# A projection stage whose small mixed products are placed between the tiles of an earlier loop

## The chip, the cores and the metric

The kernel runs on one core of a Trainium2 chip. What is compared is the device time of one execution in microseconds (us), as the median of several runs. The engines are called TensorE (PE in the profile, PEld for its weight loads), VectorE (DVE), ScalarE (ACT), GpSimd (POOL) and SyncE (SP, which here only starts transfers). Each engine works through its own list of instructions in order and waits at semaphores for the others.

## What is computed

One layer of a mixed model over 2048 prompt tokens and 8 sequences of 16 sample tokens, 2176 rows of width 1024 (17 tiles of 128). The change touches only the "loras" of the token mixer. In the reference they are:

```
h = rmsnorm(x, norm_mix_w) * (1 + sc1) + sh1
dh = shift_right(h, h_prev) - h
xw, xa, xg = h + dh * mu[0], h + dh * mu[1], h + dh * mu[2]
w_pre = rw_w0 + tanh(xw @ rw_w1) @ rw_w2
a     = sigmoid(rw_a0 + (xa @ rw_a1) @ rw_a2)
g     = sigmoid(xg @ rw_g1) @ rw_g2
```

`rw_w1` and `rw_a1` are 1024 by 64, `rw_g1` is 1024 by 128. The rest of the layer (two recurrences, an output product, routed experts) is the same before and after.

## The kernel before

The first part of the kernel, `project`, has three stages in a row.

**The tile loop** (m = 0 to 16). For each tile of 128 tokens ACT and DVE normalise the rows, PE turns them (`turn`, L432), ACT and DVE write the turned rows scaled and shifted into `hT` (`keep_h`, L606 and L794), PE multiplies them with one 512-column block of `w_in` (`i_columns`, 16 matrix instructions at L444), ACT copies the result out (`keep_i`, L614). Behind each tile but the first PE also does one eighth of a modulation product (`late_modulation`, L415), whose weights POOL loads two buffers ahead (L274). POOL loads the loras' first weights (`lora_w`, L271) in the middle of that list, at n = 8.

**The lora stage.** There are 40 steps, n = 8 g + k: g is one of four groups of 512 tokens or the last one of 128, k one of eight slices of the width. For a step, ACT writes three scaled copies of a slice of `hT` into one of three buffers `mixed` (`scale_h`, L639), DVE adds the shifted slice to each (`mix_h`, L838), and PE multiplies them into two PSUM banks (`lora`, L487 and L488). ACT may refill a buffer when PE has used it (`mixed_used`). After a group ACT squashes the banks into `te` (`keep_lora`, L647 to L649) and PE makes four gate tiles from it (`gate`, L497), which ACT copies into one of two `stage` buffers (`keep_gate`, L656) from which SP stores them (L364). The groups use two pairs of banks in turn. On PE a group's four gates stand behind steps 5 and 6 of the next group; on ACT its four copies stand behind `scale_h` of step 7, and ahead of `scale_h` of the group after that. A second thing hangs on DVE's list: `keep_mod(2)` (L774, L778) behind the first mix.

**The pair loop**: 20 passes of larger products (`gemm`, L523 to L554) with their vector work. It begins on PE when all gates are copied and `te` is complete (L513 to L516). POOL loads its weights, `wt` (L277) and five blocks `wc` (L282), as soon as the tile loop is over.

PE's list sets the order around the change: all tiles, then a transpose of the last tokens (L476), then all 40 steps with the gates between them, then the pairs. ACT's and DVE's lists follow the same order.

Of the kernel before, what the change touches and what calls it, by code (L numbers as in the profile page):

```python
# [130 lines left out]
def project(nc, t, bonus, ends, normed, held, early):  # L131

    names = []
    with ExitStack() as ctx:
# [5 lines left out]
        def ev(name):  # L140

            if name not in sems:
                sems[name] = sem_of(nc, names, "pj_" + name)
            return sems[name]
# [4 lines left out]
        NG = 5  # L149
        PAIRS = 4 * NG  # L150
        LORA_GROUPS = SEQ // 512


        hT = normed
        hT_pad = sb("hT_pad", [128, KD, NSEQ, DEC + 1])
# [96 lines left out]
        def column(name, c):  # L252

            k = PRM[name] + c
            return prm[:, k:k + 1]

        block = ctx.enter_context(nc.Block())

        @block.gpsimd
        def _(eng):  # L260
            w_in = t["w_in"][0].rearrange("(k p) n -> p k n", p=128)
            eng.memset(one[:, :], 1.0)
            eng.memset(cT[:, :, :], 0.0).then_inc(ev("cT_cleared"), 1)
            eng.wait_ge(ev("ada_seen"), 1)
            eng.dma_start(wt[:, :, :], w_in[:, :, COL_I:COL_I + 512]).then_inc(ev("wt_in"), 16)
            for n in range(2 * KD):
                k, r = n % KD, 1 + n // KD
                if n == KD:
                    for j, name in enumerate(("rw_w1", "rw_a1", "rw_g1")):
                        c0, cn = 64 * j, 64 if j < 2 else 128  # L270
                        eng.dma_start(lora_w[:, :, c0:c0 + cn], t[name][0].rearrange("(k p) n -> p k n", p=128)).then_inc(ev("lora_in"), 16)  # L271
                if n >= 2:
                    eng.wait_ge(ev("ada_used"), n - 1)
                eng.dma_start(ada[:, n % 2, :], t["w_ada"][0, 128 * k:128 * k + 128, 2048 * r:2048 * r + 2048]).then_inc(ev(f"ada_in{n % 2}"), 16)  # L274
            eng.wait_ge(ev("ada_used"), 2 * KD)
            eng.wait_ge(ev("i_done"), NT)
            eng.dma_start(wt[:, :, :], w_in[:, :, COL_G:COL_G + 512]).then_inc(ev("wt_in"), 16)  # L277
            for c in range(4):
                for j, c0 in enumerate((COL_R, COL_K, COL_V, COL_Q, COL_F)):
                    if c:  # L280
                        eng.wait_ge(ev(("r_made", "k_made", "v_made", "q_made", "f_made")[j]), NG * c)
                    eng.dma_start(wc[:, j, :, :], w_in[:, :, c0 + 128 * c:c0 + 128 * c + 128]).then_inc(ev(f"wc_in{j}"), 16)  # L282
            eng.wait_ge(ev("late_in"), 96)
            for m in late:
                eng.wait_ge(ev("late_gated"), m - late[0] + 1)
                eng.tensor_tensor(late_rows(m), late_rows(m), norm_row[:, :], ALU.mult).then_inc(ev("gs_ready"), 1)
# [118 lines left out]
        def _(eng):  # L405
# [41 lines left out]
            def late_modulation(n):  # L447
# [5 lines left out]
                eng.wait_ge(ev(f"ada_in{n % 2}"), 16 * (n // 2 + 1))  # L453
                modulation(1 + n // KD, n % KD, ada[:, n % 2, :])

            turn(0)
            eng.wait_ge(ev("mod_done"), 1)
            for q in range(4):
# [2 lines left out]
            for m in range(NT):  # L461
                if m + 1 < NT:
                    turn(m + 1)
                i_columns(m)
                if m == 1:
                    eng.wait_ge(ev("prm_in"), 128)
                    eng.transpose(P[6][:, 0:N_PRM], prm_rows[:, :], ident[0:N_PRM, 0:N_PRM])
                    for k in range(KD):
                        ins = eng.transpose(P[6][:, 64 + 8 * k:72 + 8 * k], shift_rows[:, 128 * k:128 * k + 128], ident[0:8, 0:8])
                    ins.then_inc(ev("prm_turned"), 1)  # L470
                if m:
                    late_modulation(m - 1)
# [3 lines left out]
                ins = eng.transpose(P[k // 4][0:1 + NSEQ, 128 * (k % 4):128 * (k % 4) + 128], hT[:, k, SEQ:T + 1:DEC], ident[:, :])  # L476
            ins.then_inc(ev("ends_turned"), 1)

            def lora(g, k):

                n, w = KD * g + k, 512 if g < LORA_GROUPS else 128
                eng.wait_ge(ev("mixed_ready"), n + 1)
                if k == 0 and g >= 2:
                    eng.wait_ge(ev("lora_read"), g - 1)
                low, high = (P[5], P[6]) if g % 2 == 0 else (P[7], P[4])
                for j in range(2):
                    eng.matmul(low[64 * j:64 * j + 64, 0:w], lora_w[:, k, 64 * j:64 * j + 64], mixed[:, n % 3, j, 0:w], start=(k == 0), stop=(k == KD - 1))  # L487
                eng.matmul(high[:, 0:w], lora_w[:, k, 128:256], mixed[:, n % 3, 2, 0:w], start=(k == 0), stop=(k == KD - 1)).then_inc(ev("mixed_used"), 1)  # L488

            def gate(m):  # L490

                if m == 0:
# [4 lines left out]
                ins = eng.matmul(P[2 + m % 2][:, :], te[:, 1, 128 * m:128 * m + 128], fg2[:, :], start=True, stop=True)  # L497
                ins.then_inc(ev("gate_made"), 1)

            eng.wait_ge(ev("lora_in"), 48)  # L500
            for g in range(LORA_GROUPS + 1):
                if g == 1:
                    eng.wait_ge(ev("mod_read"), 3)
                for k in range(KD):
                    lora(g, k)
                    if g and k in (5, 6):
                        if k == 5:
                            eng.wait_ge(ev("lora_read"), g)
                        for q in range(2 * (k - 5), 2 * (k - 5) + 2):
                            gate(4 * g - 4 + q)  # L510
            eng.wait_ge(ev("lora_read"), LORA_GROUPS + 1)
            gate(PT)
            eng.wait_ge(ev("lora_kept"), NG)  # L513
            eng.wait_ge(ev("ends_kept"), 2)
            eng.wait_ge(ev("mod_read"), 3)
            eng.wait_ge(ev("gate_kept"), NT)  # L516
# [65 lines left out]
        def _(eng):  # L582
# [30 lines left out]
                    eng.wait_ge(ev(f"stage_out{m % 2}"), 16 * (m // 2))  # L613
                eng.copy(stage[:, m % 2, :], P[2 + m % 2][:, :]).then_inc(ev("i_kept"), 1)  # L614

            norm(0)
            norm(1)
            for m in range(NT):
                if m < PT:
                    keep_h(m)  # L620
                if m + 2 < NT:
                    norm(m + 2)
                if m:
                    keep_i(m - 1)
            keep_i(NT - 1)
            eng.wait_ge(ev("ends_turned"), 1)
            eng.copy(ends_rows[0:1 + NSEQ, 0:512], P[0][0:1 + NSEQ, :]).then_inc(ev("ends_kept"), 1)
            eng.copy(ends_rows[0:1 + NSEQ, 512:1024], P[1][0:1 + NSEQ, :]).then_inc(ev("ends_kept"), 1)

            def scale_h(g, k):  # L630

                n, w = KD * g + k, 512 if g < LORA_GROUPS else 128
                if n >= 3:
                    eng.wait_ge(ev("mixed_used"), n - 2)
                else:
# [6 lines left out]
            def keep_lora(g):  # L642

                eng.wait_ge(ev("mixed_used"), KD * g + KD)
                w, k0 = 512 if g < LORA_GROUPS else 128, 512 * g
                low, high = (P[5], P[6]) if g % 2 == 0 else (P[7], P[4])
                eng.activation(te[0:64, 0, k0:k0 + w], low[0:64, 0:w], ACT.Sigmoid, scale=2.0)  # L647
                eng.copy(te[64:128, 0, k0:k0 + w], low[64:128, 0:w])
                eng.activation(te[:, 1, k0:k0 + w], high[:, 0:w], ACT.Sigmoid).then_inc(ev("lora_read"), 1)  # L649

            def keep_gate(m):

# [2 lines left out]
                eng.wait_ge(ev(f"stage_out{p}"), 16 * (len(range(p, NT, 2)) + len(range((NT + p) % 2, m, 2))))  # L655
                eng.copy(stage[:, p, :], P[2 + m % 2][:, :]).then_inc(ev("gate_kept"), 1)  # L656

            for g in range(LORA_GROUPS + 1):
                for k in range(KD):
                    scale_h(g, k)  # L660
                    if g and k == 2:
                        keep_lora(g - 1)
                    if g and k == 7:
                        for q in range(4):
                            keep_gate(4 * g - 4 + q)
            keep_lora(LORA_GROUPS)
            keep_gate(PT)

# [70 lines left out]
        def _(eng):  # L739
# [49 lines left out]
            def keep_h(m):  # L789
# [7 lines left out]
                for a in range(2):  # L797
# [6 lines left out]
                    ins = eng.tensor_copy(hT_pad[:, 4 * a:4 * a + 4, :, 1:], dst)  # L804
                    ins.then_inc(ev(("hT_dve", "hT_act")[a]), 1)

            norm(0)
            norm(1)
            keep_mod(0)
# [4 lines left out]
            for m in range(NT):  # L814
# [9 lines left out]
                    eng.wait_ge(ev("prm_kept"), 1)  # L824
                if m == KD + 1:
                    keep_mod(1)

            def mix_h(g, k):

                n = KD * g + k  # L830
                eng.wait_ge(ev("mixed_scaled"), n + 1)
                for j in range(3):
                    p = PRM["mu_lora"] + KD * j + k
                    if g < LORA_GROUPS:
                        out, before = mixed[:, n % 3, j, :], hT[:, k, 512 * g:512 * g + 512]
                    else:
                        out, before = by_stream(mixed[:, n % 3, j, 0:128]), hT_pad[:, k, :, 0:DEC]
                    ins = eng.scalar_tensor_tensor(out, before, prm[:, p:p + 1], out, ALU.mult, ALU.add)  # L838
                ins.then_inc(ev("mixed_ready"), 1)

            def keep_lora(g):

                w, k0 = 512 if g < LORA_GROUPS else 128, 512 * g
                eng.wait_ge(ev("lora_read"), g + 1)
                eng.tensor_scalar(te[0:64, 0, k0:k0 + w], te[0:64, 0, k0:k0 + w], 2.0, -1.0, ALU.mult, ALU.add).then_inc(ev("lora_kept"), 1)

            for g in range(LORA_GROUPS + 1):
                for k in range(KD):
                    mix_h(g, k)
                    if g == 0 and k == 0:  # L850
                        keep_mod(2)
                    if g and k == 4:
                        keep_lora(g - 1)
            keep_lora(LORA_GROUPS)

            def keep_bonus(n, c, g):

# [2014 lines left out]
```

## Time and profile before

| | |
|---|---|
| median of 3 runs | 3002.2 us |
| lowest and highest | 2997.6, 3004.9 us |
| span of the profiled execution | 3002.4 us |
| PE busy | 2798.6 us, 93% |
| DVE busy | 1423.0 us, 47% |
| ACT busy | 888.2 us, 30% |
| POOL busy | 416.7 us, 14% |

The profiled execution's span, from its first to its last instruction, is the only time that its profile gives. Times in the rows below are us from the start of that span. In a timeline a row is a run of equal instructions: start, length, engine, line, operation, what it writes and reads, how many, and in brackets how long the engine had been idle before it and what ended that. A pipelined run can overlap the next row by a fraction of a us. In a table of stretches each engine has its busy time, and PEclk is the clock that TensorE was granted as a share of its full 2.4 GHz (0.50 is 1.2 GHz).

### The profile page before, as it was taken

Reading aid. Unit: us, or ns where it says so; the run is one execution under the profiler, and the core shown is the slowest. Engines: PE = TensorE matmul, PEld = TensorE weight load, DVE = VectorE, ACT = ScalarE, POOL = GpSimd, SP = SyncE. Lnnn points to the kernel's source line nnn. Section 1 sums busy time; section 2 is a strip of 40 time slices with the busy share of each in tenths; the row PEclk is TensorE's granted clock in tenths of the full one; section 3 lists DMA queues with packets and bytes.
Section 4 is the critical chain, followed back from the end, with each engine's and each line's share of the span. In section 5 each row is a group of like instructions: output and inputs, shape, how many; then the busy total and the mean of one; then the engine's idle time right before and its main releaser. Section 6 shows DMA issues by size and latency. Waiting matters only on the chain. (4 is left out here: it accounts for less than half of the span.)

```text
span 3002.4 us, 81057 instructions
## 1 busy us (share of the span) xinstructions
PE 2798.6 (93%) x33765; PEld 1640.7 (55%) x33766; DVE 1423.0 (47%) x3553; ACT 888.2 (30%) x1898; POOL 416.7 (14%) x633
## 2 busy tenths in 40 slices
PE   6998999999999989999998799958999999999988
PEld 3432445455454557887787455524555555555543
DVE  3246356555566647777777344561222222222218
ACT  2347244344344434444444122210000000000006
POOL 0000000000000001121123000003222222222223
PEclk8999999999999989999999799979999999999999
DMA  8641124223232396556553785555896588768858
GB/s 296 217 142 43 50 86 136 74 106 119 99 127 107 119 252 162 161 156 183 160 151 90 242 295 196 218 202 183 302 336 252 202 303 310 282 247 297 293 198 341
DMA packets 377451, 580.55 MB, mean 193 GB/s; under 512 B 56526, under 2 KB 240774, under 8 KB 374184
## 3 DMA queue, kind: packets, MB, share of 16 engines
q1 hardware_dynamic: 327176, 486.12, 47.2%
q0 software_dynamic: 18832, 70.53, 6.7%
q10 hardware_dynamic: 31248, 21.08, 2.4%
q8 instruction: 150, 2.46, 0.3%
q14 instruction: 45, 0.37, 0.0%
HBM read 412.03 MB, written 165.60 MB: 192 GB/s over the span
## 5 line engine op out<-in xcount | busy, mean ns | idle before, releaser
L523 PE MATMUL pj_P<-normed,pj_wc 128*128 128x448 f32 (+2 forms) x1600 | 594.8, 519 | 0.9 <-ACT pj_stage L656 0.9
L2714 PE MATMUL moe_PG<-wgu,moe_xT 128*32 128x256 f32 x9600 | 550.7, 381 | 0.0
L523 PEld LDWEIGHTS pj_P<-normed,pj_wc 128*128 128x128 f32 x1600 | 295.8, 190 | 259.5 <-issue 243.6
L2714 PEld LDWEIGHTS moe_PG<-wgu,moe_xT 128*32 128x32 f32 x9600 | 297.0, 110 | 206.6 <-issue 26.8
L2544 DVE TENSOR_TENSOR moe_sg<-moe_sg,moe_PG 128x128 f32<-128x128 f32 x150 | 43.1, 288 | 556.0 <-ACT moe_sg L2593 556.0
L2725 PE MATMUL moe_PTY<-wd,moe_hT 128*32 128x256 f32 x4800 | 286.5, 379 | 0.6 <-DVE moe_hT L2549 0.6
L2593 ACT ACTIVATE moe_sg<-moe_PG 128x128 f32<-128x128 f32 x150 | 41.8, 278 | 793.3 <-PE moe_PG L2714 793.3
L2132 PE MATMUL merge_PO<-merge_w,merge_mT 128*128 128x512 f32 x544 | 240.0, 599 | 0.6 <-ACT merge_mT L2178 0.6
L2725 PEld LDWEIGHTS moe_PTY<-wd,moe_hT 128*32 128x32 f32 x4800 | 155.9, 110 | 103.5 <-DVE moe_y L2537 0.7
L2132 PEld LDWEIGHTS merge_PO<-merge_w,merge_mT 128*128 128x128 f32 x544 | 102.7, 191 | 125.1 <-issue 124.4
L2636 POOL DMA_INDIRECT moe_xg<-scratch_h,moe_row x154 | 149.9, 974 | 125.7 <-POOL moe_xc L2649 114.9
L2649 POOL COPY moe_xc<-moe_xg 128x256 f32<-128x256 f32 x152 | 60.8, 400 | 508.1 <-PE moe_PTY L2700 508.1
L2537 DVE COPY moe_y<-moe_PTY 128x256 f32<-128x256 f32 x151 | 64.1, 424 | 129.8 <-PE moe_PTY L2725 129.8
L444 PE MATMUL pj_P<-pj_wt,normed 128*128 128x512 f32 x272 | 120.2, 595 | 0.0
L282 POOL DMA_DIRECT2D pj_wc<-in_w_in x20 | 17.6, 883 | 676.5 <-PE pj_P L525 639.8
L554 PE MATMUL pj_P<-pj_wt,normed 128*128 128x512 f32 x208 | 92.7, 599 | 0.0
L1808 DVE COPY_PREDICATED re_Y<-re_const,re_P 128x256 f32<-128x256 uint32 x166 | 64.4, 440 | 55.8 <-PE re_P L1339 52.8
L677 ACT ACTIVATE pj_rk<-pj_P,pj_keep_mu 128x448 f32<-128x448 f32 (+1 forms) x60 | 35.6, 602 | 184.1 <-DVEq L950 91.5
L838 DVE SCALAR_TENSOR_TENSOR pj_hk<-normed,pj_prm,pj_hk 128x512 f32<-128x512 f32 x96 | 65.5, 744 | 39.6 <-ACT pj_hk L639 39.3
L908 DVE SCALAR_TENSOR_TENSOR pj_lf<-pj_P,pj_z 128x448 f32<-128x448 f32 (+1 forms) x20 | 12.2, 611 | 151.2 <-ACT pj_z L715 151.2
L444 PEld LDWEIGHTS pj_P<-pj_wt,normed 128*128 128x128 f32 x272 | 50.7, 192 | 58.0 <-issue 58.0
L2246 DVE TENSOR_TENSOR merge_x<-merge_PO,merge_maps 128x1024 f32<-128x1024 f32 x17 | 20.8, 1225 | 124.6 <-PE merge_PO L2132 124.6
(434 smaller groups left out, 4231.6 us busy)
## 6 DMA issues: line engine op xcount, KB each, us to landing
wgu<-in_w_gate SPq DMA_DIRECT2D x32, 2048.0 KB
wgu<-in_w_up SPq DMA_DIRECT2D x32, 2048.0 KB
wd<-in_w_down SPq DMA_DIRECT2D x32, 2048.0 KB
scratch_y_rows<-merge_zeros SPq DMA_DIRECT2D x51, 512.0 KB, 4.8
scratch_hk<-pj_hk SPq DMA_DIRECT2D x16, 1344.0 KB, 5.8
normed<-scratch_hk SPq DMA_DIRECT2D x32, 640.0 KB, 7.9
re_hkf<-scratch_hk SPq DMA_DIRECT2D x32, 640.0 KB
scratch_y_rows<-moe_y ACTq DMA_DIRECT2D x604, 32.0 KB
```

The lines of the kernel that those rows point to most:

```text
L444: ins = eng.matmul(P[2 + m % 2][:, :], hT_cols(m)[:, k, :], wt[:, k, :], start=(k == 0), stop=(k == KD - 1))
L523: ins = eng.matmul(bank[:, 0:wp], wc[:, j, k, :], hT[:, k, k0:k0 + wp], start=(k == 0), stop=(k == KD - 1), skip_group_check=True)
L554: ins = eng.matmul(PQ[:, :], rows[:, k, :], wt[:, k, :], start=(k == 0), stop=(k == KD - 1))
L838: ins = eng.scalar_tensor_tensor(out, before, prm[:, p:p + 1], out, ALU.mult, ALU.add)
L1808: eng.copy_predicated(every_other(Y[lv - 1], g), level_mask(C_LEVEL_T, lv).bitcast(U32).unsqueeze(1).to_broadcast([128, 4, CH]), heads(src ...
L2132: ins = eng.matmul(PO[:, half, :], mT[:, n % 2, k, :], w[:, k, 512 * half:512 * half + 512], start=(k == 0), stop=(k == KD - 1))
L2537: eng.tensor_copy(y[p][:, :], PY[:, :]).then_inc(ev("y_kept"), 1)
L2544: eng.tensor_tensor(sg[:, :], sg[:, :], PG[:, 0, 0:128], ALU.mult).then_inc(ev("silu_made"), 1)
L2636: eng.indirect_dma_start(xg[p][:, :], None, t["h2"].rearrange("t (q c) -> (t q) c", q=4), bass.IndirectOffsetOnAxis(ap=row[:, p:p + 1], ax ...
L2649: eng.tensor_copy(xc[:, :], xg[p][:, :]).then_inc(ev("x_moved"), 1)
L2714: ins = eng.matmul(PG[32 * q:32 * q + 32, 0, 0:256].rearrange("p (a b) -> p a b", a=2), x_rows, wgu[p][:, :, k, 128 * q:128 * q + 128], st ...
L2725: ins = eng.matmul(PY[32 * n:32 * n + 32, :], hT[:, 32 * k:32 * k + 32], wd[p][:, k, 256 * n:256 * n + 256], start=(k == 0), stop=(k == KE ...
```

## The change

The 40 steps are numbered through. From the fifth tile on (m = 4), each tile's products are followed on PE by two lora steps, n = 2(m-4) and the next, and ACT's and DVE's lists get the two scalings and mixes at the end of their work for the tile. That places steps 0 to 25 in the tile loop; steps 26 to 39 stay behind it. In the loop only one pair of banks is free (P5, P6), so every group waits for `lora_read` of the one before. In the tile loop ACT copies the first three groups' banks raw into `te`; after step 27's scaling it squashes all 1536 columns in two wide instructions (`squash_early`). The gates of the first 12 tiles follow three each behind steps 28 to 31, the next four one each behind steps 36 to 39, on PE and on ACT alike. `lora_w` is loaded at n = 2 of POOL's list and no longer at n = 8, and the first block of `wc` goes ahead of `wt`.

```diff
@@ gpsimd
-                if n == KD:
+                if n == 2:
                     for j, name in enumerate(("rw_w1", "rw_a1", "rw_g1")):
...
-            eng.dma_start(wt[:, :, :], w_in[:, :, COL_G:COL_G + 512]).then_inc(ev("wt_in"), 16)
             for c in range(4):
                 for j, c0 in enumerate((COL_R, COL_K, COL_V, COL_Q, COL_F)):
+                    if c == 0 and j == 1:
+                        eng.dma_start(wt[:, :, :], w_in[:, :, COL_G:COL_G + 512]).then_inc(ev("wt_in"), 16)
@@ names (EARLY_GROUPS = 3, EARLY = 1536, N_LORA = 40, FIRST_LATE = 26)
+        def lora_steps(m):
+            return range(2 * (m - 4), 2 * (m - 4) + 2) if m >= 4 else ()
+        def lora_banks(g):
+            return (P[5], P[6]) if g < LORA_GROUPS else (P[7], P[4])
+        def lora_gates(n):
+            if FIRST_LATE + 2 <= n < KD * LORA_GROUPS:
+                return range(3 * (n - FIRST_LATE - 2), 3 * (n - FIRST_LATE - 2) + 3)
+            return range(12 + n - (N_LORA - 4), 13 + n - (N_LORA - 4)) if n >= N_LORA - 4 else ()
@@ tensor
                 i_columns(m)
+                if m == 4:
+                    eng.wait_ge(ev("lora_in"), 48)
+                for n in lora_steps(m):
+                    lora(n)
...
+            for n in range(FIRST_LATE, N_LORA):
+                lora(n)
+                for m in lora_gates(n):
+                    if m == 0:
+                        eng.wait_ge(ev("lora_squashed"), 1)
+                    if m == 12:
+                        eng.wait_ge(ev("lora_read"), LORA_GROUPS)
+                    gate(m)
             eng.wait_ge(ev("lora_read"), LORA_GROUPS + 1)
             gate(PT)
@@ scalar
+            def keep_lora(g):
+                eng.wait_ge(ev("mixed_used"), KD * g + KD)
...
+                if g < EARLY_GROUPS:
+                    eng.copy(te[:, 0, k0:k0 + w], low[:, 0:w])
+                    eng.copy(te[:, 1, k0:k0 + w], high[:, 0:w]).then_inc(ev("lora_read"), 1)
+                else:
+                    eng.activation(te[0:64, 0, k0:k0 + w], low[0:64, 0:w], ACT.Sigmoid, scale=2.0)
+                    eng.copy(te[64:128, 0, k0:k0 + w], low[64:128, 0:w])
+                    eng.activation(te[:, 1, k0:k0 + w], high[:, 0:w], ACT.Sigmoid).then_inc(ev("lora_read"), 1)
+            def squash_early():
+                eng.wait_ge(ev("lora_read"), EARLY_GROUPS)
+                eng.activation(te[:, 1, 0:EARLY], te[:, 1, 0:EARLY], ACT.Sigmoid)
+                eng.activation(te[0:64, 0, 0:EARLY], te[0:64, 0, 0:EARLY], ACT.Sigmoid, scale=2.0).then_inc(ev("lora_squashed"), 1)
...
                 if m:
                     keep_i(m - 1)
+                for n in lora_steps(m):
+                    scale_h(n)
+                if m >= 8 and m % 4 == 0:
+                    keep_lora(m // 4 - 2)
             keep_i(NT - 1)
...
+            for n in range(FIRST_LATE, N_LORA):
+                scale_h(n)
+                if n == FIRST_LATE + 1:
+                    squash_early()
+                if n == KD * LORA_GROUPS + 1:
+                    keep_lora(LORA_GROUPS - 1)
+                for m in lora_gates(n):
+                    keep_gate(m)
             keep_lora(LORA_GROUPS)
             keep_gate(PT)
@@ vector
                 if m == KD + 1:
                     keep_mod(1)
+                for n in lora_steps(m):
+                    mix_h(n)
+            for n in range(FIRST_LATE, N_LORA):
+                mix_h(n)
+                if n == FIRST_LATE:
+                    keep_mod(2)
+                if n == FIRST_LATE + 3:
+                    keep_lora("lora_squashed", 1, 0, EARLY)
+                if n == KD * LORA_GROUPS + 3:
+                    keep_lora("lora_read", LORA_GROUPS, EARLY, SEQ)
+            keep_lora("lora_read", LORA_GROUPS + 1, SEQ, T)
```

## Rows read from the trace of the kernel before

**Rows 1.** Table of stretches, the whole lora stage
```profile
192.50:309.40 116.90, 99.09 (x276) 28.28 (x275) 74.95 (x127) 88.02 (x155) 4.67 (x6) 0.90 0.23 78
```
**Rows 2.** Waits of PE in the lora stage: engine, line, releaser: us, times, longest
```profile
PE pj_P L487 <- DVE pj_hk L838: 15.9, 9, 5.2
```
**Rows 3.** Timeline of PE: a step begins and the next, two gates, a small step
```profile
208.82 1.08 PE L487 MATMUL pj_P<-pj_hk,pj_rk 128*64 128x512 f32 x4
...
210.88 1.08 PE L487 MATMUL pj_P<-pj_hk,pj_rk 128*64 128x512 f32 x4
...
258.65 1.88 PE L497 MATMUL pj_P<-pj_fg,pj_te 128*128 128x512 f32 x4
260.46 1.08 PE L487 MATMUL pj_P<-pj_hk,pj_rk 128*64 128x512 f32 x4
...
293.50 0.44 PE L487 MATMUL pj_P<-pj_hk,pj_rk 128*64 128x128 f32 x4
...
294.38 0.44 PE L487 MATMUL pj_P<-pj_hk,pj_rk 128*64 128x128 f32 x4
```
**Rows 4.** Timeline of PE: one tile of the loop to the next, and the loop's end
```profile
157.70 7.03 PE L444 MATMUL pj_P<-pj_wt,normed 128*128 128x512 f32 x16
...
166.59 7.03 PE L444 MATMUL pj_P<-pj_wt,normed 128*128 128x512 f32 x16
...
191.49 1.05 PE L476 MATMUL pj_P<-held_ident,normed 128*9 128x128 f32 x8
197.74 1.97 PE L487 MATMUL pj_P<-pj_hk,pj_rk 128*64 128x512 f32 x4 [5.20 <-DVE pj_hk L838]
```
**Rows 5.** Timeline of ACT in the tile loop
```profile
155.88 0.59 ACT L614 COPY pj_stage<-pj_P 128x512 f32<-128x512 f32 x1 [3.67 <-PE pj_P L444]
```
**Rows 6.** Timeline of PE: the wait for the next group's first step
```profile
244.37 1.95 PE L487 MATMUL pj_P<-pj_hk,pj_rk 128*64 128x512 f32 x4 [2.57 <-DVE pj_hk L838]
```
**Rows 7.** Timeline of ACT and of DVE over the same stretch
```profile
239.77 0.59 ACT L656 COPY pj_stage<-pj_P 128x512 f32<-128x512 f32 x1 [0.27 <-PE pj_P L497]
240.25 5.63 ACT L639 ACTIVATE pj_hk<-normed,pj_keep_mu 128x512 f32<-128x512 f32 x9
...
242.24 6.05 DVE L838 SCALAR_TENSOR_TENSOR pj_hk<-normed,pj_prm,pj_hk 128x512 f32<-128x512 f32 x9 [5.97 <-ACT pj_hk L639]
```
**Rows 8.** Timeline of ACT: the first scalings, the table, the small scalings
```profile
193.54 5.62 ACT L639 ACTIVATE pj_hk<-normed,pj_keep_mu 128x512 f32<-128x512 f32 x9
...
219.24 1.28 ACT L647 ACT_TABLE_LOAD   x1
...
290.68 2.73 ACT L639 ACTIVATE pj_hk<-normed,pj_keep_mu 128x128 f32<-128x128 f32 x9
```
**Rows 9.** Timeline of ACT: gate copies with a store to wait for
```profile
303.18 0.59 ACT L656 COPY pj_stage<-pj_P 128x512 f32<-128x512 f32 x1 [0.57 <-PE pj_P L497]
...
305.87 0.59 ACT L656 COPY pj_stage<-pj_P 128x512 f32<-128x512 f32 x1 [0.45 <-DMA scratch_tm<-pj_stage]
```
**Rows 10.** Timeline of PE: the last gate and the pair loop's start
```profile
307.36 1.13 PE L497 MATMUL pj_P<-pj_fg,pj_te 128*128 128x512 f32 x2 [0.92 <-ACT pj_te L649]
309.36 7.91 PE L523 MATMUL pj_P<-normed,pj_wc 128*128 128x448 f32 x16 [0.88 <-ACT pj_stage L656]
```
**Rows 11.** Table of stretches: clock with waits between, and behind single waits
```profile
21.00:40.00 19.00, 8.40 (x44) 2.80 (x36) 3.42 (x8) 1.41 (x5) 0.00 (x0) 0.63 1.02 382
197.50:203.50 6.00, 5.76 (x10) 1.12 (x10) 5.44 (x9) 3.41 (x6) 0.00 (x0) 0.50 1.03 329
244.30:248.30 4.00, 3.93 (x8) 0.97 (x10) 3.99 (x7) 3.36 (x7) 0.00 (x0) 0.57 0.00 0
```
**Rows 12.** Start of the kernel: ACT's wait for tile 4, PE's turn of it
```profile
52.57 1.06 ACT L594 ACTIVATE pj_rk<-pj_rk 128x1024 f32<-128x1024 f32 x1 [0.61 <-DMA pj_rk<-in_x_prompt]
...
67.88 1.09 PE L432 MATMUL pj_P<-held_ident,pj_rk 128*128 128x128 f32 x8
```
**Rows 13.** Timeline of POOL: the first load of the loras' weights
```profile
104.35 0.90 POOL L271 DMA_DIRECT2D pj_rk<-in_rw_w  x1
```

More of the change, by code:

```diff
@@ L151, in project @@
         LORA_GROUPS = SEQ // 512
+        EARLY_GROUPS = LORA_GROUPS - 1
+        EARLY = 512 * EARLY_GROUPS
+        N_LORA = KD * (LORA_GROUPS + 1)
+        FIRST_LATE = 2 * (NT - 4)
         hT = normed
@@ L454, in late_modulation, with lora @@
                 modulation(1 + n // KD, n % KD, ada[:, n % 2, :])
+            def lora(n):
+                g, k, w = n // KD, n % KD, 512 if n < KD * LORA_GROUPS else 128
+                eng.wait_ge(ev("mixed_ready"), n + 1)
+                if k == 0 and 0 < g < LORA_GROUPS:
+                    eng.wait_ge(ev("lora_read"), g)
+                if k == 0 and g == LORA_GROUPS:
+                    eng.wait_ge(ev("mod_read"), 3)
+                low, high = lora_banks(g)
+                for j in range(2):
+                    eng.matmul(low[64 * j:64 * j + 64, 0:w], lora_w[:, k, 64 * j:64 * j + 64], mixed[:, n % 3, j, 0:w], start=(k == 0), stop=(k == KD - 1))
+                eng.matmul(high[:, 0:w], lora_w[:, k, 128:256], mixed[:, n % 3, 2, 0:w], start=(k == 0), stop=(k == KD - 1)).then_inc(ev("mixed_used"), 1)
             turn(0)
@@ L477, in _ @@
             ins.then_inc(ev("ends_turned"), 1)
[L479 to L488, printed above, removed]
             def gate(m):
@@ L498, in gate @@
                 ins.then_inc(ev("gate_made"), 1)
[L500 to L510, printed above, removed]
+            for n in range(FIRST_LATE, N_LORA):
[6 more added lines that the diff above has]
+                    gate(m)
             eng.wait_ge(ev("lora_read"), LORA_GROUPS + 1)
             gate(PT)
-            eng.wait_ge(ev("lora_kept"), NG)
+            eng.wait_ge(ev("lora_kept"), 3)
             eng.wait_ge(ev("ends_kept"), 2)
@@ L614, in keep_i, with scale_h @@
                 eng.copy(stage[:, m % 2, :], P[2 + m % 2][:, :]).then_inc(ev("i_kept"), 1)
[L616 to L632, printed above, removed]
+            def scale_h(n):
+                g, k, w = n // KD, n % KD, 512 if n < KD * LORA_GROUPS else 128
                 if n >= 3:
@@ L645, in keep_lora @@
                 w, k0 = 512 if g < LORA_GROUPS else 128, 512 * g
[L646 to L649, printed above, removed]
+                low, high = lora_banks(g)
+                if g < EARLY_GROUPS:
[9 more added lines that the diff above has]
+                eng.activation(te[0:64, 0, 0:EARLY], te[0:64, 0, 0:EARLY], ACT.Sigmoid, scale=2.0).then_inc(ev("lora_squashed"), 1)
+            norm(0)
+            norm(1)
+            for m in range(NT):
+                if m < PT:
+                    keep_h(m)
+                if m + 2 < NT:
+                    norm(m + 2)
+                if m:
+                    keep_i(m - 1)
+                for n in lora_steps(m):
+                    scale_h(n)
+                if m >= 8 and m % 4 == 0:
+                    keep_lora(m // 4 - 2)
+            keep_i(NT - 1)
+            eng.wait_ge(ev("ends_turned"), 1)
+            eng.copy(ends_rows[0:1 + NSEQ, 0:512], P[0][0:1 + NSEQ, :]).then_inc(ev("ends_kept"), 1)
+            eng.copy(ends_rows[0:1 + NSEQ, 512:1024], P[1][0:1 + NSEQ, :]).then_inc(ev("ends_kept"), 1)
             def keep_gate(m):
@@ L656, in keep_gate @@
                 eng.copy(stage[:, p, :], P[2 + m % 2][:, :]).then_inc(ev("gate_kept"), 1)
[L658 to L665, printed above, removed]
+            for n in range(FIRST_LATE, N_LORA):
[6 more added lines that the diff above has]
+                    keep_gate(m)
             keep_lora(LORA_GROUPS)
@@ L805, in keep_h, with mix_h, keep_lora @@
                     ins.then_inc(ev(("hT_dve", "hT_act")[a]), 1)
+            def mix_h(n):
+                g, k = n // KD, n % KD
+                eng.wait_ge(ev("mixed_scaled"), n + 1)
+                for j in range(3):
+                    p = PRM["mu_lora"] + KD * j + k
+                    if g < LORA_GROUPS:
+                        out, before = mixed[:, n % 3, j, :], hT[:, k, 512 * g:512 * g + 512]
+                    else:
+                        out, before = by_stream(mixed[:, n % 3, j, 0:128]), hT_pad[:, k, :, 0:DEC]
+                    ins = eng.scalar_tensor_tensor(out, before, prm[:, p:p + 1], out, ALU.mult, ALU.add)
+                ins.then_inc(ev("mixed_ready"), 1)
+            def keep_lora(name, count, k0, k1):
+                eng.wait_ge(ev(name), count)
+                eng.tensor_scalar(te[0:64, 0, k0:k1], te[0:64, 0, k0:k1], 2.0, -1.0, ALU.mult, ALU.add).then_inc(ev("lora_kept"), 1)
             norm(0)
@@ L826, in _ @@
                     keep_mod(1)
[L828 to L854, printed above, removed]
+                for n in lora_steps(m):
[9 more added lines that the diff above has]
+            keep_lora("lora_read", LORA_GROUPS + 1, SEQ, T)
             def keep_bonus(n, c, g):
```

## Prediction

> **What bounds the kernel now.** I read the table of stretches first, then PE's timeline, its waits, and ACT's and DVE's timelines. In the tile loop PE is never idle: a tile follows the last in 166.59 - 157.70 = 8.89 us [rows 4], and ACT waits 3.67 us for PE ahead of one copy alone in every tile [rows 5]. From the end of the loop's last transpose, 191.49 + 1.05 = 192.54, to the first product of the pair loop at 309.36 [rows 4, 10] the lora stage takes 116.8 us. At full clock PE's work in it is 32 large steps of 210.88 - 208.82 = 2.06 us, 8 small ones of 294.38 - 293.50 = 0.88 us, and 17 gates of (260.46 - 258.65) / 2 = 0.91 us [rows 3]: 65.9 + 7.0 + 15.4 = 88.3 us. PE is idle for 15.9 us while DVE mixes [rows 2] and 0.92 + 0.88 us at the end [rows 10], 17.7 in all. The other 10.8 us are matrix work at the lower clock; the stretch's mean is 0.90 [rows 1]. So 28.5 us are there to be won, and no more. PE, idle in 17.7 of 116.8 us, is the bound of both stages; behind the stage the pair loop starts on PE at once, so what the stage gains or loses should reach the end of the kernel.
>
> **The steps in the tile loop.** 26 large steps move there: 26 x 2.06 = +53.6 us for PE. A tile from the fifth on takes 8.89 + 4.12 = 13.0 us. ACT gets two scalings of 5.62 / 3 = 1.87 us [rows 8] and DVE two mixes of 6.05 / 3 = 2.02 us [rows 7]. Count from the start of a tile's turn on PE: its first product ends near 8.0, ACT's copy of it (0.59 us, [rows 5]) at 8.9, the scalings for the next tile at 10.8 and 12.7, the mixes at 12.9 and 14.9, which is 1.9 us into the next tile, while PE asks for them 8.0 us into it. Every buffer is free by then: the second scaling wants the step that PE ends at 10.1. The raw copies of a group's banks (2 x 0.59 us) end 0.9 us into a tile, also before 8.0. So the loop hides all of ACT's and DVE's part, with 6 us to spare, and waiting costs nothing there; if the cover failed, each us late would cost 13 tiles one us each.
>
> **The steps behind the loop.** Here lies the point. On ACT's list `scale_h(29)` now stands behind `keep_gate(2)`, which waits for a gate that PE makes only after `lora(28)`. The same holds at each of steps 28 to 31 and 36 to 39. So three scaled buffers don't help: PE makes step and gates, ACT copies the last gate, only then scales the next step, DVE mixes it, and PE waits for all of that. The trace of before shows this chain once per group: the copy of the fourth gate starts at 239.77, scaling at 240.25, mixing at 242.24, and PE goes on at 244.37 [rows 6, 7], 4.60 us after the gate was there. PE was idle for only 2.57 of them since step 7 still lay between; after the change nothing does. There is a second wait in it: a third gate's copy takes the buffer of the first, whose store must have landed. In the rows a copy ends at 303.77 and the next one on its buffer starts at 305.87, 2.10 us later [rows 9]. The third gate is there 0.63 + 2.10 - 1.85 = 0.88 us too early.
>
> I write out the late part with t = 0 at the last transpose, at full clock but for the rows' own low stretch at its start:
> - Opening. Copies, scaling, mixing: step 26 at 5.2, as before [rows 4]. It and most of 27 at half clock, to 12.1, as in the old trace. ACT has two scalings done at 4.8, then the table load of 1.28 [rows 8] and two instructions of 1536 columns. No row has that width; 1024 columns take 1.06 [rows 12], so in proportion 1.6 us each (bounds: one 512-wide copy of 0.59 three times, 1.8, and 1.06). Done at 9.2, scaling 28 at 11.1, mix 13.2, step 28 at 13.4: the squash costs PE 1.3 us of waiting. The table was loaded in the old stage too.
> - Steps 28 to 31: work 2.06 + 3 x 0.91 = 4.78, then 0.04 + 0.88 + 4.60. That is 10.3 us a step, of which PE idles 5.5. Step 31 starts at 13.4 + 3 x 10.3 = 44.3 and its gates end at 49.1.
> - Steps 32 to 36: small scalings of 2.73 / 3 = 0.91 us [rows 8] with mixes of the same length. Step 32 at 52.5; ACT's three squashing instructions for the fourth group (1.8 us) come between; step 36 at 58.3, gate 12 ready at 60.1.
> - Steps 37 to 39: gate copy 0.59, scaling 0.91, mix 0.9, and 1.8 of work with 0.1 of hand-over: 4.3 us each; gate 15 at 73.0.
> - End: its copy, the last squashing (0.8), gate 16 with its copy as before [rows 10]: pair loop at 76.3.
>
> Against the old 116.8 that saves 40.5 us; the loop costs 53.6; **+13.1 us** at full clock.
>
> **The clock.** After a wait of 5.20 us the matrix work of 197.5 to 203.5 ran at 0.50, after one of 2.57 us that of 244.3 to 248.3 at 0.57 [rows 4, 6, 11]: 6.0 and 4.0 us of work, some 2.9 and 1.8 us lost. Where short work and waits alternate, from 21 to 40 us with PE busy in 8.40 of 19.0, the mean was 0.63 [rows 11]. After the change four waits of some 5.5 us (ahead of 29, 30, 31, 32) and four of 2.5 us stand in a row, with 4.8 and 1.8 us of work between. I take 2.5 us lost at each of three large starts (7.5), 1 at steps 32 and 33, 1.8 at each of 37, 38, 39 and 0.9 at the last gate: 15 us. Bounds: none lost, and all work from 28 to 31 at half (3 x 4.8, less the store's 0.88 that it hides, 12) with all small steps at half, 26. The trace holds both kinds and is nearer to the middle value, since each loss that it shows is 1.8 to 2.9.
>
> The Trainium skill (TensorE: Matmul & The Clock Gate, "HAM oscillation — how this bites in real kernels") says that a matmul loop which waits for its data in each turn starts every turn at the low clock. By that alone all of steps 29 to 31 could run at half, and the sum would go to its upper bound. The trace bears out the mechanism, with 0.63 in the one stretch that alternates.
>
> **The other edits.** POOL's three loads of `lora_w` move from 104.35 us [rows 13] to the start, behind `wt` and the first two modulation blocks on its queue, and ahead of nothing that waits. They share the transfer engines with SP's loads. The one load that somebody waited for there is tile 4's: ACT began at 52.57 after 0.61 us [rows 12]. PE turns that tile at 67.88, and 1 MB more at the 382 GB/s of that stretch [rows 11] is 2.7 us: covered by a wide margin. Price 0; 2.7 us if it hit tile 0's modulation instead, 4 if short rows move slower. On POOL's own list three issues of 0.90 us [rows 13] come ahead of a wait of tens of us. `wc` ahead of `wt`: 4.6 MB at that rate are 12 us, and the pair loop comes 76 us after them; price 0. Raw copies replace squashing one for one. DVE's `keep_mod(2)` stays where it was, its `te` pass of 1536 columns follows mix 29 while DVE waits for ACT anyway.
>
> **Sum.** 3002.4 + 13.1 + 15 = 3030.5. The profiled execution stands 0.2 us above the median of 3002.2, so no correction. A difference under 0.3%, 9 us, is what a measurement of this kernel can't tell from no change.
>
> **Rivals.**
> - A, the clock stays up in the late part: only the +13.1, 3015.5. For it: 49% busy PE in steps 28 to 31 with 4.8 us pieces. Against it: three out of three longer waits in the stage were followed by low clock.
> - B, all late matrix work at half and some start-up delay: 3002.4 + 13.1 + 26 + 4 = 3045.5.
> - C, faster: ACT and DVE cover the late steps. PE's late work is 6 x 2.06 + 7.0 + 15.4 = 34.8; the change wins as soon as its waits and low clock stay under 116.8 - 53.6 - 34.8 = 28.4 us. With the opening (5.2 idle, 3 low, 1.3) and 1.8 at the end it would come out at 34.8 + 11.3 + 53.6 - 116.8 = -17.1, 2985. This needs scalings that run ahead of the gate copies; the list order forbids it: for steps 28 to 31 alone the waits are 22 us.
> - D, the tile loop isn't covered: with one us of wait per tile, +13 on top of the forecast, 3043. Against it: 6 us of slack.
>
> **Chances.** Forecast (3020 to 3040) 0.66; A 0.12; B 0.08; C 0.05; D 0.05; the rest, within 0.3%, 0.04. From these: faster 0.05, same 0.06 (part of A's lower edge), slower 0.89. Range 3012 to 3046.
>
> **What would show it.** Right: PE without waits in tiles 4 to 16 and a period of 13.0 us there; PE's wait for DVE's mix three times 5.5 us or so, at lower clock behind them; late part 76 to 102 us. Wrong: a period longer than 13 us, PE waits under 2 us at steps 29 to 31, or a late part under 63 us (no slower than before).

## The result and the profile after

The changed kernel took 3039.1 us (median of 4 runs) beside 3000.2 us of the kernel before, a ratio of 1.0116 with an interval of 1.0096 to 1.0137: 29 to 41 us slower. Run again beside the other experiments it took 3035.4 us beside 3001.6, a ratio of 1.0107 (1.0090 to 1.0124). The forecast was 3030.5 us, 28 us slower.

The trace of the changed kernel has a span of 3039.3 us, 36.9 above the old one. In the tile loop PE's rows repeat as foreseen. The columns are those of [rows 4].

```profile
118.28 7.03 PE L460 MATMUL pj_P<-pj_wt,normed 128*128 128x512 f32 x16
125.25 1.08 PE L482 MATMUL pj_P<-pj_hk,pj_rk 128*64 128x512 f32 x4
126.25 1.12 PE L483 MATMUL pj_P<-pj_hk,pj_rk 128*128 128x512 f32 x2
127.31 1.08 PE L482 MATMUL pj_P<-pj_hk,pj_rk 128*64 128x512 f32 x4
128.32 1.12 PE L483 MATMUL pj_P<-pj_hk,pj_rk 128*128 128x512 f32 x2
129.38 1.06 PE L431 MATMUL pj_P<-pj_wc,pj_cT 128*32 128x512 f32 x8
130.37 1.09 PE L448 MATMUL pj_P<-held_ident,pj_rk 128*128 128x128 f32 x8
131.30 7.03 PE L460 MATMUL pj_P<-pj_wt,normed 128*128 128x512 f32 x16
```

A tile takes 131.30 - 118.28 = 13.02 us with no wait: the loop hides ScalarE's and VectorE's share in full, and PE pays 4.13 us for two steps. Behind the loop the same engine's timeline looks like this, from the last transpose through steps 26 to 31:

```profile
246.72 1.05 PE L509 MATMUL pj_P<-held_ident,normed 128*9 128x128 f32 x8
252.87 1.98 PE L482 MATMUL pj_P<-pj_hk,pj_rk 128*64 128x512 f32 x4 [5.10 <-DVE pj_hk L850]
...
260.71 1.08 PE L482 MATMUL pj_P<-pj_hk,pj_rk 128*64 128x512 f32 x4 [1.31 <-DVE pj_hk L850]
261.72 1.13 PE L483 MATMUL pj_P<-pj_hk,pj_rk 128*128 128x512 f32 x2
262.68 2.82 PE L519 MATMUL pj_P<-pj_fg,pj_te 128*128 128x512 f32 x6
271.05 1.97 PE L482 MATMUL pj_P<-pj_hk,pj_rk 128*64 128x512 f32 x4 [5.55 <-DVE pj_hk L850]
272.96 2.06 PE L483 MATMUL pj_P<-pj_hk,pj_rk 128*128 128x512 f32 x2
274.83 2.85 PE L519 MATMUL pj_P<-pj_fg,pj_te 128*128 128x512 f32 x6
283.21 1.98 PE L482 MATMUL pj_P<-pj_hk,pj_rk 128*64 128x512 f32 x4 [5.53 <-DVE pj_hk L850]
...
339.58 8.02 PE L542 MATMUL pj_P<-normed,pj_wc 128*128 128x448 f32 x16 [0.88 <-ACT pj_stage L689]
```

From 247.77 to 339.58 the late part takes 91.8 us; the forecast was 76.3 + 15 = 91.3. ScalarE's timeline over one step shows the chain that PE waits for:

```profile
275.91 0.58 ACT L689 COPY pj_stage<-pj_P 128x512 f32<-128x512 f32 x1 [7.02 <-PE pj_P L519]
276.77 0.58 ACT L689 COPY pj_stage<-pj_P 128x512 f32<-128x512 f32 x1 [0.27 <-PE pj_P L519]
278.62 0.58 ACT L689 COPY pj_stage<-pj_P 128x512 f32<-128x512 f32 x1 [1.26 <-DMA scratch_tm<-pj_stage]
279.10 1.94 ACT L644 ACTIVATE pj_hk<-normed,pj_keep_mu 128x512 f32<-128x512 f32 x3
```

ScalarE sits idle for 7.02 us before a step's first gate is there, although the next step's data (`hT`, a free `mixed` buffer) has long been ready. Then it copies, waits for a store, and only then scales. VectorE's mix follows at 281.07 and PE goes on at 283.21. The table of stretches gives the clock of the late part: first steps 29, 30 and 31 with their gates, then all that follows.

```profile
271.00:277.70 6.70, 6.62 (x12) 2.03 (x12) 0.86 (x1) 1.17 (x2) 0.00 (x0) 0.71 0.05 20
283.20:290.60 7.40, 7.37 (x12) 2.30 (x12) 0.00 (x0) 1.17 (x2) 0.00 (x0) 0.64 0.05 19
296.10:303.80 7.70, 7.66 (x12) 2.52 (x12) 0.00 (x0) 1.17 (x2) 0.00 (x0) 0.61 0.08 28
309.10:339.60 30.50, 20.09 (x59) 8.65 (x59) 6.62 (x24) 10.53 (x29) 0.00 (x0) 0.50 0.09 34
```

The waits of PE over the late part (engine, line, releaser: us, times, longest) answer to [rows 2]:

```profile
PE pj_P L482 <- DVE pj_hk L850: 36.5, 10, 5.5
PE pj_P L519 <- ACT pj_te L658: 1.4, 1, 1.4
PE pj_P L542 <- ACT pj_stage L689: 0.9, 1, 0.9
```

Where did the 36.9 us go? The pair loop starts at 339.58, where it started at 309.36 [rows 10]: 30.2 us are in the projection, 55.2 more in front of the last transpose and 25.0 less behind it. The table of stretches, cut at the pair loop's start, the recurrence's first product and the output product's first, shows the rest; before:

```profile
309.36:1084.86 775.50, 761.08 (x2457) 399.99 (x2457) 455.87 (x1130) 307.08 (x469) 18.25 (x20) 0.99 0.32 109
1084.86:1687.58 602.72, 530.80 (x13996) 456.49 (x13997) 421.28 (x1011) 240.19 (x584) 104.31 (x87) 0.96 0.58 160
1687.58:3002.40 1314.82, 1240.21 (x16411) 682.16 (x16410) 418.16 (x1169) 191.78 (x539) 275.73 (x495) 0.97 0.72 263
```

and after:

```profile
339.58:1115.34 775.76, 761.23 (x2457) 400.06 (x2457) 456.33 (x1130) 306.91 (x469) 18.25 (x20) 0.99 0.32 109
1115.34:1723.41 608.07, 532.62 (x13997) 459.30 (x13997) 420.93 (x1011) 239.85 (x584) 104.24 (x87) 0.95 0.58 158
1723.41:3039.30 1315.89, 1241.20 (x16411) 682.24 (x16410) 418.53 (x1169) 191.61 (x539) 275.00 (x495) 0.97 0.72 263
```

The recurrence, whose code is the same, is 5.4 us longer in this trace, the other two stages 0.3 and 1.1 us.

### The profile page after: what moved, and what is told of

Read it like the earlier page. It is cut to its first block and busy times, and to the rows that moved or that the text cites. A ratio compares the mean times of both kernels' runs of the same rounds, so it can differ in the third digit from the quotient of the medians.

```text
span 3039.3 us, 81052 instructions
## 1 busy us (share of the span) xinstructions
PE 2811.3 (92%) x33765; PEld 1647.3 (54%) x33766; DVE 1422.6 (47%) x3551; ACT 885.6 (29%) x1897; POOL 415.6 (14%) x633
## 5 line engine op out<-in xcount | busy, mean ns | idle before, releaser
L460 PEld LDWEIGHTS pj_P<-pj_wt,normed 128*128 128x128 f32 x272 | 51.2, 193 | 59.1 <-issue 59.1
```

What stands on the lines that cost most here:

```text
L460: ins = eng.matmul(P[2 + m % 2][:, :], hT_cols(m)[:, k, :], wt[:, k, :], start=(k == 0), stop=(k == KD - 1))
```

## The experiments

My theory: PE waits in the late part because on ScalarE's list a scaling stands behind gate copies; those waits drag the clock down; the loop and the moved loads cost nothing beyond the 53.6 us of matrix work. Rivals: the store behind a third gate sets the pace, or the squash or the mixes do; low clock costs nothing, as PE waits anyway; the early load slows the start.

**Scalings ahead of the gate copies.** ScalarE's list alone is changed:

```diff
                 if n == KD * LORA_GROUPS + 1:
                     keep_lora(LORA_GROUPS - 1)
-                for m in lora_gates(n):
+                for m in lora_gates(n - 1):
                     keep_gate(m)
+            for m in lora_gates(N_LORA - 1):
+                keep_gate(m)
```

> ScalarE's list alone is changed against the changed kernel: behind the tile loop the copies of a step's gates stand behind the scaling of the next step, at steps 28 to 31 and 36 to 39. My theory (the late steps wait because a scaling stands behind gate copies): PE's four waits of 5.5 us and three of 2.5 us nearly vanish, most low clock with them, the late part shrinks from 91.8 to about 56 us, and the kernel takes 3003 us, 36 us less than the changed kernel. Rival 1 (the store that a third gate's copy waits for sets the pace): each step with three gates still takes over 8 us, 3025. Rival 2 (VectorE's mixes or the squash are the limit): no change, 3039.

It took 2998.0 us beside 3003.9 of the kernel before, ratio 0.998 (0.9968 to 0.9992), some 40 us less than the changed kernel (3039.1 in another set; with only its loads moved back, below, 3038.2 in this one). Its late part, 246.85 to 303.04, is 56.2 us. PE at steps 28 to 31:

```profile
261.76 2.82 PE L519 MATMUL pj_P<-pj_fg,pj_te 128*128 128x512 f32 x6
264.52 1.08 PE L482 MATMUL pj_P<-pj_hk,pj_rk 128*64 128x512 f32 x4
...
270.17 1.08 PE L482 MATMUL pj_P<-pj_hk,pj_rk 128*64 128x512 f32 x4 [0.52 <-DVE pj_hk L852]
...
275.18 1.08 PE L482 MATMUL pj_P<-pj_hk,pj_rk 128*64 128x512 f32 x4 [0.22 <-DVE pj_hk L852]
...
285.41 0.70 PE L482 MATMUL pj_P<-pj_hk,pj_rk 128*64 128x128 f32 x4 [4.65 <-DVE pj_hk L852]
```

Three waits of 5.5 us have become 0, 0.5 and 0.2, with the same work, mixes and squash on every engine. Both rivals fall for these steps. The fourth wait, ahead of step 32, is gone too, but one of 4.65 us ahead of step 33 is new: the copy of gate 11 waits 3.3 us for a store there.

**The same at steps 28 to 31 only** (`lora_gates(n - 1 if n < 36 else n)`, without the added loop at the end).

> As the run above, but only at steps 28 to 31. My theory: 25 us less than the changed kernel, 3014, of which some 20 us waits and the rest low clock; the three waits of 2.5 us at steps 37 to 39 remain. The difference to the run above, 11 us, is what the small steps' order costs. If the two places don't add up, the waits merely move.

3009.9 us beside 3003.9, ratio 1.0026 (1.0013 to 1.0038); late part 67.2 us. The two places add up: 91.8 to 67.2 is 24.6 us for the large steps, 67.2 to 56.2 is 11.0 for the small ones, 25 and 11 expected.

**The waits kept, the clock held up.** Behind the gates of a step PE gets products that nobody reads:

```diff
                     gate(m)
+                for _ in range(11 if len(lora_gates(n)) == 3 else 5 if len(lora_gates(n)) else 0):
+                    eng.matmul((P[7] if n < 32 else P[5])[:, :], fg2[:, 0:128], fg2[:, :], start=True, stop=True)
```

> The changed kernel's lists with all their waits, but behind the gates of each of steps 28 to 31 PE does 11 matrix products of 128x512 into a bank that nobody reads, and 5 behind those of 36 to 39 (about 4.8 and 2.2 us, a little less than the waits there). My theory of the price (waits plus lower clock): the scalings and mixes come just as late, the clock stays at 1.00, and the late part loses 15 of its 18 us of low clock: 3024. Rival (waits alone make the loss, low clock is hidden behind ScalarE's chain): 3037 to 3039, or more if the added products delay the steps.

3042.3 us beside 3003.9, and it tells nothing on the theory: 11 such products filled 9.6 us and not 4.8, so that the steps with three gates came every 14.2 us, where the changed kernel has 10.3 to 13.1. I had taken one for 0.44 us; a product of 512 columns in 32-bit floats stands as two MATMUL records of 0.44 us in these traces. The next run has the right number, 6 and 2.

> The run with added products again, with their number cut: one took 0.87 us and not 0.44, so that 11 filled 9.6 us and delayed each step by 2. Now 6 behind the gates of each of steps 28 to 31 (5.2 us of a wait of 5.5) and 2 behind those of 36 to 39 (1.7 of 2.5). My theory (waits plus lower clock): the next scalings and mixes come as before, the clock stays at 1.00 behind step 28, and the late part falls from 91.8 us by the low clock from step 29 on, 15 us: 3024. Rival (waits alone): 3039.

3021.2 us beside 3001.6, and 14.3 us less than the changed kernel in the same set (3035.4). The late part, 246.54 to 323.46, is 76.9 us, 14.9 less than the changed kernel's 91.8. PE's waits for the mixes, with the fill in between, and its clock (columns as above):

```profile
264.12 5.31 PE L531 MATMUL pj_P<-pj_fg 128*128 128x512 f32 x12
271.02 1.08 PE L482 MATMUL pj_P<-pj_hk,pj_rk 128*64 128x512 f32 x4 [1.59 <-DVE pj_hk L852]
```

```profile
246.60:323.40 76.80, 63.67 (x182) 24.86 (x182) 22.08 (x47) 35.66 (x70) 4.58 (x6) 0.96 0.34 118
```

Nothing useful was added, and from 259.4 us on the clock is 1.00; the 0.96 is the opening's low stretch alone. ScalarE's chain is the same but for two stores: at step 28 its third copy waits 2.5 us for one and not 1.3, at step 31 1.3 and not 3.2, of which the fill there, longer than that shorter wait, gives back 1.7. Together these take about 1 us from the gain, so they don't explain it. Beside the second trace of the changed kernel, in which the clock came back sooner (late part 89.6 us), the gain is 12.7 us. So some 13 to 15 us were the clock, and the price of an empty wait on PE has two parts, its length and the slow work behind it.

**The moved loads undone.** `lora_w` at `n == 4`, `wt` ahead of all of `wc`.

> The changed kernel with the loras' weights loaded at n = 4 of POOL's list and wt ahead of the first block of wc again. My theory (these two edits cost nothing): 3039, no difference. Rival: the early load slows the start; then the first tile's products, 9.2 us in the changed kernel and 7.6 before, are back at 7.6 and the kernel gains 1.6 us or more.

3038.2 us beside 3003.9; late part 91.5 us. No difference. The first tile's products took 8.8 us here, and 7.6 in the run "The opening, too" below, which keeps the early load; over all traces they take 7.6 to 9.2 us. From 40 to 45 us the granted clock was 0.50 here and 0.69 in that run, 0.50 in the changed kernel and 0.70 before: the difference is the moment at which the clock comes back after the start, and not the load.

**The changed kernel again.**

> The changed kernel once more, beside the others on this chip. The projection's traces put the change at 30 us where the pair loop starts; the first comparison of whole times gave 39. My theory (the rest of the kernel is the same and scatters by some us between executions): 30 to 36 us over the kernel before. Rival (something behind the projection got slower by 7 us too): 37 us or more, and a trace with the same 5 us more in the recurrence.

33.8 us over the kernel before. Its pair loop starts at 336.72, 27.4 us late, and its recurrence takes 609.1 us. The theory's number holds, but so does part of the rival's: twice the recurrence was over 608 us. Below.

**The opening, too.** On top of the scalings ahead:

```diff
             keep_i(NT - 1)
-            eng.wait_ge(ev("ends_turned"), 1)
-            eng.copy(ends_rows[0:1 + NSEQ, 0:512], ...)
-            eng.copy(ends_rows[0:1 + NSEQ, 512:1024], ...)
...
                 if n == FIRST_LATE + 1:
                     squash_early()
+                if n == FIRST_LATE + 2:
+                    eng.wait_ge(ev("ends_turned"), 1)
+                    eng.copy(ends_rows[0:1 + NSEQ, 0:512], ...)
+                    eng.copy(ends_rows[0:1 + NSEQ, 512:1024], ...)
```

> The version with scalings ahead of gate copies, and ScalarE scales steps 26 and 27 and squashes before it waits for the last transpose; the copies of that transpose and VectorE's keep_mod(2) come one step later. My theory: the opening wait of 5.1 us and its low clock of 2.5 us go, a wait of some 2 us ahead of step 28 stays; 6 to 7 us less than that version: 2991. Rival (the opening wait just moves to step 28): 2998.

2999.3 us beside 3001.6, no better than the version it is built on; late part 57.5 us and not 50. The opening wait went (step 26 follows the transpose at once), but ScalarE's timeline shows what took its place:

```profile
256.53 0.59 ACT L685 COPY pj_stage<-pj_P 128x512 f32<-128x512 f32 x1 [0.27 <-PE pj_P L519]
263.85 0.59 ACT L685 COPY pj_stage<-pj_P 128x512 f32<-128x512 f32 x1 [6.73 <-DMA scratch_tm<-pj_stage]
```

The first gate, whose copy ends at 256.3, is stored while `wt` and `wc` still load (4.6 MB), and its store takes 7.6 us to free the buffer instead of 2.1. Being 7 us earlier made the gates collide with a transfer that they had missed before. Neither the theory nor the rival had this.

**Gate copies two steps behind**, `lora_gates(n - 2)`, and ahead of the fourth group's squash.

> The version above with the gate copies of a step behind the scaling of the step after next, and ahead of the fourth group's squashing. My theory: the waits ahead of steps 30, 33 and 34 (0.5, 4.6 and 1.1 us in the first version with scalings ahead) come from copies that wait for a store, and go for the most part with some low clock: 4 to 6 us less than the version above, 2986. Rival (three gates a step are bound by the store, wherever the copies stand): no difference to it, or the third gate of each step waits instead.

3000.0 us beside 3001.6, late part 54.7 us. The wait ahead of 33 moved to 34 (3.9 us), the collision with the loads stayed (3.7 us). The rival is nearer. The last gate copy ahead of step 34's scaling waits 1.7 us for a store, and the squash, which stands there too, takes another 1.7. Whether more `stage` buffers would take these waits away was not tried.

**`wt` loaded 5 us earlier**, when the tiles' products are done:

```diff
-            eng.wait_ge(ev("ada_used"), 2 * KD)
             eng.wait_ge(ev("i_done"), NT)
+            eng.dma_start(wt[:, :, :], w_in[:, :, COL_G:COL_G + 512]).then_inc(ev("wt_in"), 16)
+            eng.wait_ge(ev("ada_used"), 2 * KD)
```

> The last version (two ahead), with wt issued as soon as the tiles' products are done and not only when the last modulation block is used; wc follows as before. In that version the first gate's store took 7 us to land behind 4.6 MB of loads, and PE waited 3.7 and 0.6 us for the copies behind it. My theory: the loads end some 4 us earlier, the store lands in 2 to 4 us, PE's wait in step 29 and the low clock behind it (about 3 us) go: late part 48 to 50 us instead of 54.7, kernel 5 us faster, 2995 beside a kernel before of 3002. Rival (the loads still overlap the store, because POOL's issuing sets their start): no difference.

2991.3 us beside 3001.8, ratio **0.9966** (0.9952 to 0.9979): 10 us faster than the kernel before, 44 to 48 faster than the change as it was made, whose runs belong to other sets. ScalarE's wait for the first gate's store is down from 6.34 to 2.90 us, the late part to 51.1 us, and the pair loop starts at 298.54, 10.8 us sooner than in the kernel before. The late part misses the expected 48 to 50: the wait ahead of step 34 grew from 3.9 to 5.65 us, as the copy of gate 11 now waits 3.4 us for its store.

**The first groups squashed in the loop** instead of raw copies, and no wide squash.

> That kernel, with the first three groups squashed in the tile loop from their banks (two table loads of 1.28 us each time) and no wide squash behind it. My theory (ScalarE has 5 us of slack a tile, the wide squash costs the wait ahead of step 28): PE's period in the loop stays 13.02 us at all tiles, the wait of 2.2 us ahead of step 28 goes, late part 2 to 4 us shorter. Rival (the raw copy is what keeps the loop free of waits): PE waits at tiles 8, 12 and 16, and the loop gets longer by 2 us or more at each.

2993.6 us, ratio 0.9969 (0.9955 to 0.9983), late part 51.2 us: the same. PE has no wait in the loop. ScalarE at tile 8, the squash and the first of the table loads:

```profile
125.89 2.55 ACT L643 ACTIVATE pj_hk<-normed,pj_keep_mu 128x512 f32<-128x512 f32 x4
128.45 1.28 ACT L651 ACT_TABLE_LOAD   x1
129.75 0.59 ACT L651 ACTIVATE pj_te<-pj_P 64x512 f32<-64x512 f32 x1
...
133.99 1.28 ACT L614 ACT_TABLE_LOAD   x1
```

There are more of them than the two per squash that were expected. In each of the six norms behind the first squash the two activations (L614 and L616) have a load each, twelve beside the three of the squashes; the trace of the version before has none from tile 8 on but the wide squash's, at the loop's end. These 15 loads are 19 us of ScalarE, and the loop still hides them. The wait of 2.2 us ahead of step 28 went as expected, and came back one step on: the first gates are copied 4 us earlier, the third copy waits 5.25 us for its store, and PE waits 2.65 us for it where it waited 0.29. So for the kernel's time the raw copies are neither needed nor harmful.

**The kernel before, with the same cure**: the four copies of a group behind the next group's first scaling.

```diff
-                    if g and k == 7:
+                    if g >= 2 and k == 0:
                         for q in range(4):
-                            keep_gate(4 * g - 4 + q)
+                            keep_gate(4 * g - 8 + q)
+            for q in range(4):
+                keep_gate(4 * LORA_GROUPS - 4 + q)
```

> The kernel before, with nothing moved into the tile loop; on ScalarE the copies of a group's four gates stand behind the next group's first scaling and not ahead of it. My theory (the same list order makes both kernels wait): the waits of 2.6 us at two group ends and part of those among the small steps go, with 2 to 3 us of low clock at each; lora stage 105 to 108 us instead of 116.8, kernel 10 us faster than before, 2992. Rival (only the change's finer interleaving makes this order matter): no difference to before.

2999.3 us beside 3001.8, ratio 0.9994 (0.9985 to 1.0003): no difference that the times tell, where 10 us were expected. In its trace the lora stage is 110.0 us instead of 116.8 (105 to 108 expected), as the waits of 2.57 us at two group ends shrink to 0.51 and 1.14 and the clock behind them stays at 1.00. The pair loop starts 7.3 us sooner and the profiled execution's span is 7.6 us shorter, yet the median only 2.5; why the other executions don't show it stays open. The mechanism is in the old kernel too, three times instead of eight and half covered by step 7.

## Why the prediction was right, and where it wasn't

- **The loop hides the mixes and costs 53.6 us.** Right: a period of 13.02 us (13.0), no wait. The last transpose ends 55.2 us later than before; 53.7 of it are the steps (26 x 2.065), 1.5 the scatter of the first tile's clock.
- **ScalarE's list makes PE wait at each step with gates.** Right in place and size: 5.55, 5.53, 5.52 us for 5.5, and 2.47 us three times for 2.5; the squash cost 1.31 us for 1.3. The two runs that move the copies show the cause: 24.6 and 11.0 us. (The 49% busy PE that rival A counts is 4.78 / 10.3 = 46% by the prediction's own numbers.)
- **The wait ahead of step 32** was put at 3.4 us and measured 5.42. That term of the sum failed: I gave the store behind the twelfth gate the 2.10 us of [rows 9], and it held its buffer for 4.3 us (the copy begun at 301.82 ended at 302.40, the next on that buffer began at 306.74).

```profile
301.82 0.58 ACT L689 COPY pj_stage<-pj_P 128x512 f32<-128x512 f32 x1 [7.89 <-PE pj_P L519]
306.74 0.58 ACT L689 COPY pj_stage<-pj_P 128x512 f32<-128x512 f32 x1 [3.22 <-DMA scratch_tm<-pj_stage]
309.17 0.69 PE L482 MATMUL pj_P<-pj_hk,pj_rk 128*64 128x128 f32 x4 [5.42 <-DVE pj_hk L850]
```

  That the late part came out at 91.8 for 91.3 us all the same is luck. Between steps 32 and 36 the forecast has 58.3 - 52.5 = 5.8 us for 3.5 us of work, a wait of 2.3, and PE waited 0.65 there; and step 28 came 12.9 us behind the transpose and not 13.4.
- **The clock, 15 us.** Right as a sum (15.5 by the lengths of PE's rows), and shown by the run with short fills (14.9, or 12.7 beside the second trace). Its parts shifted: 7.3 us at steps 29 to 31 (7.5), 3.3 at 32 to 36 with gate 12 (1), 4.0 at 37 to 39 (5.4), 0.9 at the last gate. The old stage bore the mechanism out more often than the prediction says: four of its waits were over 2 us (5.20, 2.80, 2.57, 2.57), and low clock followed each. The rule of the Trainium skill (TensorE: Matmul & The Clock Gate) that the prediction weighed has each turn start at the low clock; it did, but recovered within steps 29 to 31, the three rows of 0.61 to 0.71 above, so that less was lost there than that rule alone would give. The small steps stayed at 0.50 throughout in this trace.
- **Loads and raw copies at price 0.** Right, by one run each.
- **"What the stage gains or loses should reach the end of the kernel".** It did, but more came on top. The stage lost 30.2 us in the first trace and 27.4 in the second, 28.1 forecast; the medians rose by 38.9 and 33.8. In the traces the surplus lies in the recurrence: 602.7 us before, 608.1 and 609.1 after. In the other traces, in the order of the runs above, it took 609.1 and 601.8 (scalings ahead, everywhere and in part), 609.6 and 605.1 (long and short fills), 605.9 (moved loads undone), 605.3, 605.8, 607.6 and 606.4 (the four from the opening version on) and 601.7 (the kernel before with its copies moved). It doesn't follow the moment at which it began: with the scalings ahead everywhere it began 9 us sooner than in the kernel before and took 6.4 us longer.

```profile
1075.66:1684.78 609.12, 535.22 (x13996) 460.39 (x13997) 421.06 (x1011) 239.96 (x585) 104.26 (x87) 0.95 0.58 158
```

  Both kernels with the old tile loop are at the short end, but so is one with the new loop (601.8). Each of them but the changed kernel has one trace, so scatter between executions and an effect of the change can't be told apart here. Why the same instructions take up to 8 us more is open. The forecast had no term for it; its difference to the medians, 8.6 and 4.9 us, is of that size.

## What to carry to other kernels

When two kinds of work are interleaved on one engine's list, ask for each pair of neighbours whether the first waits for something that the consumer makes only after the previous piece; if so, put the next piece's preparation ahead of it, as buffers alone don't help. Four moved lines turned a loss of 35 us into a small gain here. A wait on TensorE is to be priced with the slow work behind it, and making one engine earlier is to be checked against the transfers that it now meets: twice a gain of some us was given back to stores queued among weight loads.

## What was unexpected in the hardware

- A store of 256 KB freed its buffer in 2.1 us on quiet transfer engines, in 7.6 us while 4.6 MB of loads were under way, and in 3.7 to 4.3 us for gate 9 in seven traces with nothing else to see beside it, though in 2.1 us in both runs with fills. This is unexplained.
- After waits of 5.5 us with 4.8 us of work between, the clock came back to full within each step; after waits of 2.5 us with 1.8 us of work it never did in the first trace (0.50 over 30.5 us) and only in places in the second (0.56 over the same stretch). By the us of work the shorter waits were the dearer ones: 4.0 us lost on 5.4, against 7.3 on 14.3.
- A table load took 1.28 us, began as the activation before it ended (125.89 + 2.55, 128.45), and the next one began 0.02 us behind it (128.45 + 1.28, 129.75). Squashing in the loop brought twelve more loads with it: the norm's two activations, which had none ahead of the first squash, had one each behind it. The Trainium skill (ScalarE: Activation LUTs, "What ACT_TABLE_LOAD costs") gives the same 1283 ns and adds a drain of about 1380 ns to each switch; no such gap stands in the rows here.
